# Down projection's weights cast on the way into SBUF in loop three, without their DRAM to DRAM casts

### What is the reference?

```python
h = _rmsnorm(x, norm_pre_mix)
m, new_conv, new_hg = _mixer(h, conv_prefix, hg_state, mem_k, mem_v, ...)   # three gated branches, then w_out
x = x + _rmsnorm(m, norm_post_mix)
h = _rmsnorm(x, norm_pre_ffn)
f = silu(einsum('bld,df->blf', h, w_ffn_gate)) * einsum('bld,df->blf', h, w_ffn_up)   # d_ff = 2816
f = einsum('blf,fd->bld', f, w_ffn_down)
x = x + _rmsnorm(f, norm_post_ffn)
```

### What does the change do?

Six of the 36 casts of the list, those of the down weights, go. The six list steps in p3's tiles are dropped, so the steps of the sample group and of loop two keep their number. `wfd` is loaded by GpSimd's DMAs straight from the float32 `w_late`, cast on the way, behind the same two waits; SyncE's 11 loads from `b_late` go. SyncE's wait for the last cast now names the last gate and up piece.

```diff
-            ffn = [("ffn", c) for c in range(O_FGU, N_LATE, 4096)]
+            ffn = [("ffn", c) for c in range(O_FGU, O_FD, 4096)]
...
-                        c1 = min(k + 4096, N_LATE)
+                        c1 = k + 4096
...
-                        to_bf16(2 if tt % 2 else 1)
+                        if G.gi < 3:
+                            to_bf16(2 if tt % 2 else 1)
...
                 root(("x", ti), 1.0 / 1024, EPS)
+            pool.wait_ge(*tr_done.at("h2", 16))
+            pool.wait_ge(*x1_out[0].at(16))
+            for i in range(11):
+                pool.dma_start(out=wfd[:, 2 * i:2 * i + 2, :], in_=w_late[:, O_FD + 2048 * i:O_FD + 2048 * i + 2048].rearrange("p (k e) -> p k e", k=2)).then_inc(*wd_in.up(i))
             for ti in range(17):
                 root(("F", ti), 1.0 / 1024, EPS)
...
-                            sp.wait_ge(*bf_done["ffn"].at(N_LATE - 2048))
+                            sp.wait_ge(*bf_done["ffn"].at(O_FD - 4096))
...
             w3_load(5)
-            sp.wait_ge(*tr_done.at("h2", 16))
-            sp.wait_ge(*x1_out[0].at(16))
-            for i in range(11):
-                sp.dma_start(out=wfd[:, 2 * i:2 * i + 2, :], in_=b_late[:, O_FD + 2048 * i:O_FD + 2048 * i + 2048].rearrange("p (k e) -> p k e", k=2)).then_inc(*wd_in.up(i))
             h2_store(SG)
```

### What did one profiled run look like?

How to read it: one execution, slowest core, us unless ns; L and a number is a source line. 1 busy time by engine, 2 the same in 40 slices (tenths; PEclk the granted TensorE clock), 3 DMA queues, 4 the chain that set the end, 5 groups by cost and what they waited for, 6 DMA issues and landing times.

```text
span 1438.1 us, 23474 instructions; the slowest of 8 cores (1415.8 to 1438.1 us)
## 1 busy us (share of the span) xinstructions
PE 1254.9 (87%) x8220; PEld 629.6 (44%) x8220; DVE 662.6 (46%) x1017; ACT 511.7 (36%) x1087; POOL 249.1 (17%) x373
## 2 busy tenths in 40 slices
PE   1797987897987634999998998799999999999997
PEld 0344434444445433444443444444444444444455
DVE  5736866877966445345545555431221122132122
ACT  3337647657556453223323333331111111111111
POOL 5404414424424123001111101100000000000000
PEclk9899989999998755899999999999999999999999
DMA  9984974947837999925565131695020030030020
GB/s 203 180 146 76 145 118 81 162 97 124 158 77 110 159 286 308 357 70 153 114 133 160 58 104 49 209 344 200 30 88 1 18 130 0 1 117 30 1 96 31
DMA packets 47518, 176.96 MB, mean 123 GB/s; under 512 B 12251, under 2 KB 13275, under 8 KB 37405
## 3 DMA queue, kind: packets, MB, share of 16 engines
q0 software_dynamic: 11520, 55.06, 25.6%
q1 hardware_dynamic: 35885, 120.42, 24.9%
HBM read 182.86 MB, written 77.20 MB: 181 GB/s over the span
## 4 chain that ended last, share of the span: by engine, by line
PE 70%; DMA 9%; DVE 7%; issue 6%; ACT 5%; POOL 2%; DVEq 0%; SPq 0%; ACTq 0%; POOLq 0%
PE Q L477 55%; PE Q L873 11%; DMA br_d<-arena 3%; PE Q L603 2%; DMA h_d<-arena 1%; DMA arena<-w1q 1%; DMA arena<-b_kt 1%; ACT arena L1062 1%; DMA o_nhs<-arena 1%; ACT arena L900 1%; DMA x_d<-arena 1%; DMA arena<-x_all 1%; DVE arena L1345 1%; DVE arena L1436 1%; DVE arena L1457 1%
## 5 line engine op out<-in xcount | busy, mean ns | idle before, releaser
L477 PE MATMUL Q<-arena 128*128 128x512 bf16 (+3 forms) x5096 | 946.6, 347 | 95.3 <-DMA arena<-w1q 10.6
L477 PEld LDWEIGHTS Q<-arena 128*128 128x128 bf16 x5096 | 460.7, 101 | 576.9 <-issue 142.8
L1618 DVE TENSOR_TENSOR arena<-arena,Q 128x512 bf16<-128x512 f32 (+1 forms) x110 | 66.8, 608 | 262.6 <-PE Q L477 260.6
L1629 POOL TENSOR_SCALAR stat<-stat 128x1 f32<-128x1 f32 x70 | 19.0, 271 | 829.1 <-ACT arena L900 828.0
L873 PE MATMUL Q<-arena 128*128 128x512 bf16 x748 | 162.3, 379 | 0.0
L1247 ACT ACTIVATE arena<-Q 128x512 f32<-128x512 f32 (+1 forms) x110 | 58.7, 533 | 282.8 <-PE Q L477 278.7
L1205 ACT ACTIVATE arena<-Q 128x512 f32<-128x512 f32 (+1 forms) x120 | 63.3, 533 | 172.6 <-PE Q L477 160.6
L1571 DVE SCALAR_TENSOR_TENSOR arena<-arena,Q 128x512 f32<-128x512 f32 (+1 forms) x120 | 71.0, 605 | 91.7 <-PE Q L477 73.0
L873 PEld LDWEIGHTS Q<-arena 128*128 128x128 bf16 x748 | 73.2, 98 | 88.0
L900 ACT ACTIVATE arena<-Q 128x1024 bf16<-128x1024 f32 x34 | 34.8, 1023 | 161.6 <-PE Q L873 118.9
L1600 DVE SCALAR_TENSOR_TENSOR arena<-Q,stat,gA 128x1024 f32<-128x1024 f32 x17 | 21.8, 1283 | 111.1 <-POOL stat L1631 111.1
(11 more groups left out here) (174 smaller groups left out, 1082.0 us busy)
## 6 DMA issues: line engine op xcount, KB each, us to landing
b_late<-w_late POOLq DMA_DIRECT2D x27, 1024.0 KB, 16.0
arena<-x_all SPq DMA_DIRECT2D x34, 512.0 KB, 5.0
arena<-b_late SPq DMA_DIRECT2D x10, 1024.0 KB, 12.5
arena<-b_late SPq DMA_DIRECT2D x8, 1152.0 KB, 19.1
x_d<-arena SPq DMA_DIRECT2D x17, 512.0 KB, 5.8
arena<-x_d SPq DMA_DIRECT2D x17, 512.0 KB, 3.3
y<-arena SPq DMA_DIRECT2D x17, 512.0 KB, 2.6
arena<-b_late SPq DMA_DIRECT2D x13, 512.0 KB, 17.6
```

Source lines behind the costliest of these rows:

```text
L477: ins = pe.matmul(out, lhsT=a, rhs=b, start=(start and i == 0), stop=(stop and i == n - 1))
L1618: dve.tensor_tensor(act3(j)[:, 0:G.W], sg3(j % 2)[:, 0:G.W], bank(2 * (j % 2) + 1)[:, 0:G.W], op=ALU.mult).then_inc(*act_ready.up(G.name, j))
```

### What were the times without the change?

| what | us |
| --- | --- |
| time before, median of 3 runs | 1435.05 (1430.71 to 1438.78) |
| the profiled execution, its slowest core (core 3) | span 1438.1 |
| spans of the eight cores | 1415.8 to 1438.1 |
| TensorE busy, of the span | 1254.9 (87%) |
| TensorE busy from 490 to 580 us, three stretches of 30 us | 13.74, 11.67, 17.99 |
| share of the DMA engines in use from 460 to 490, 490 to 520, 520 to 550, 550 to 580 us | 1.00, 0.91, 0.99, 1.00 |
| what they moved there, GB/s | 144, 222, 317, 305 |
| SyncE issues the 11 loads of `wfd` | 954.88 to 969.55 |
| first gate and up matmuls of loop three without a gap | from 951.92 |
| first down projection's matmuls | from 1017.53 |

### What did the forecast say?

Full DMA engines were taken to bound loop one's passage to the sample group, TensorE the kernel from 952 us. The store wait's 8 to 12 us plus overlapping gains made about 13 us, giving 1422 us, 1408 to 1437 in eight of ten cases.

### Faster or slower?

Change in run time: -0.65%.

The changed kernel takes 1427.69 us (median of 20 runs) against 1438.94 us for the kernel before (20 runs). Seven of the 20 runs before and one of the 20 after took 1484 us or more, in a slower state of the chip; without them, as in every number over runs that follows, the two medians are 1435.05 and 1427.58 us. The ratio is 0.9935, with a 95% interval of 0.9920 to 0.9951. In the two profiled executions the slowest core went from 1438.1 to 1428.4 us, and the mean span of the eight cores from 1427.5 to 1412.8 us, 14.7 us less.

What follows compares the result with a forecast made beforehand.

Steps and rivals of the forecast that it cites:

- TensorE's gaps: Loop one, 494 and 503 us: gaps of 4.61 and 5.32 us may be instructions coming late through the DMA engines.
- The wait for the branch store: Loop one, before the sample group's keys: 16.74 us of waiting falls to an estimated 5 us, bringing back 8 to 12 us.
- the overlap: Loop one: the gain from TensorE's two gaps, 4.61 and 5.32 us, overlaps with the 8 to 12 us from the store wait.
- The price per cast: Casting queue: 25.6% of 1438.1 us for 55.06 MB, or 6.7 us of all engines per MB.
- the backlog: Loop one: six casts of 1.05 MB, about 42 us, fill the DMA engines from 450 to 490 us.
- The sum: Loop one: all gains together, about 13 us off.
- the state store: Loop one: part of its 14.04 us on the chain comes back, overlapping with the 8 to 12 us gain.
- TensorE busy less than half of the time: Loop one, around 443 to 580 us: DMA engines are full while TensorE works less than half of the time.
- the stretch from 510 us on: Loop one, sample group: the stage's own traffic fills the engines and only starts earlier.
- Kept in loop two: Loop two: the about 13 us off loop one are kept, as loop two is bound by TensorE.
- Loop three: Down weights issued at 955 us, landed near 1002, needed at 1017; no stall on most cores, a microsecond or so in sum.
- the float32 reads of eight cores would halve the rate: Loop three: weights at 1030 to 1040 us, stall 13 to 23 us; 1447 us if loop one gives little; slower 0.09.

### Why was the prediction right, and where its steps missed?

**Main cause.** Six DRAM to DRAM casts left the stretch in which loop one passes to the sample group. There they had shared the DMA engines with SyncE's stores and loads, packet for packet, so that the 512 KB store of a branch output (`br_d`), for which GpSimd's first load of the sample group's keys waits, took 17.9 us in place of 3.5 us. TensorE's gaps in the sample group's convolution shrank at the same time. From this convolution's start to the first key load the cores took 21.4 us before and 6.4 us after, on average. Moving those casts to loop two, with the down weights loaded as before, gave the whole gain (ratio 0.988, loop one's end from 572.1 to 555.7 us); the direct load alone gave none (ratio 1.001); the same six casts, all issued behind the last prompt tile, made the kernel 2.2% slower than before.

**The time.** The forecast was 13 us off, to 1422 us, within 1408 to 1437 us; the kernel took 1427.69 us, and the ratio says 9.3 us off (0.0065 x 1435). In the two profiled executions the mean core gained 14.7 us and the slowest 9.7 us. On the slowest core the way from the convolution to the end of loop one fell by 8.3 us (85.4 to 77.1), against 13.4 us on average (86.7 to 73.3). Cores enter this stretch up to 14 us apart in either kernel (478.8 to 492.1 us before, 479.2 to 493.0 after), and the slowest of the profiled runs are among the late ones. Part of this may be the draw of two executions: the slowest core stood 10.6 us above the mean of the cores before and 15.6 us after, where it is 12.5 us on average of the runs of either kernel that have all cores on record. Why the whole kernel gained less than the mean core is not shown.

**The wait for the branch store.** That GpSimd's keys would no longer wait long for this store was forecast to bring 8 to 12 us, with some 5 us left. The store landed in 3.5 us, and the wait fell from 16.74 to 5.47 us on the slowest core and from 18.6 to 3.5 us on average, now ended by the convolution on seven of eight cores. Right, and on average more than forecast, for the reason in the next paragraph. The store was held up not by the casts alone but also by SyncE's own four state loads, which stood ahead of it on the same queue and took 36.5 us in the median to land beside the casts, and 6.1 us without them.

**TensorE's gaps.** Of the two gaps of 4.61 and 5.32 us in and behind the convolution the prediction said that instructions coming late through the same DMA engines were a possible reason, and that the gaps overlap with the store's gain. They shrank to 1.55 and 1.94 us: from the convolution's start to the first transpose behind it the cores took 16.7 us before and 7.7 us after, and before, an instruction packet went through the DMA engines some 3 us before each gap ended. The step that failed is the overlap. The key load came some 9 us after the convolution's end (502.94 to 511.65 us on core 3); with the store alone in time it would still have waited for the late convolution. By this reading the 15 us are some 9 us from the store and some 6 from the shorter convolution (12.0 us before, 5.5 after, on average), which neither gives alone; no run separates the two. The gaps go with the casts in the other kernels too: 4.61 and 5.32 us again with all six casts behind the last prompt tile, 1.60 and 1.91 us with them moved to loop two. That late instruction packets cause the gaps was argued from the traces and not tested by itself.

**The price per cast.** The prediction took 6.7 us of all engines per MB from the whole span, and counted it as time that passes. From 480 to 500 us, beside SyncE's transfers, the casts moved 2.09 MB in 20 us, 9.6 us per MB, with 77.7% of the engines' time; so the backlog lasted past 500 us, and not to 490 us. This is the mis-sized term. With all six casts behind the last prompt tile it was 10.8 us per MB, and the same price had led to a forecast of 5 to 10 us for that kernel, where 32 us were measured.

**The sum.** The 13 us are 8 to 12 us for the wait and a rest for which the prediction gives no row. Loop one ended 14.5 us earlier on average of the cores. That this is near 13 is in part luck, as the overlap was taken too large and the gain of the state store, below, did not come. The prediction also had TensorE busy less than half of the time from 443 us on; from 443 to 490 us it was busy 35.3 of 47 us, and less than half only from 490 to 580 us (43.4 of 90 us).

**The state store.** Of the 14.04 us that SyncE's store of the sample group's states (`o_nhs`) stood on the chain, a part was to come back. None did: it is 14.73 us after. Behind the key loads the engines are full with the stage's own traffic, as the prediction said of the stretch from 510 us on, and the way from the key load to the end of loop one went from 65.3 to 66.9 us.

**Kept in loop two.** That the gain of loop one would be kept was right: 434.8 and 434.0 us from the end of loop one to the first down projection.

**Loop three.** The forecast was 47 us from issue to the last landing, and no stall. On the slowest core it was at most 47.6 us from the first issue (945.15 to 992.8 us), with the first down projection at 1007.35 us and no gap before it. That the float32 reads of eight cores would halve the rate, which would have made the kernel slower, did not come about.

### What carries over to other kernels?

Look at when a background transfer runs before you look at how many bytes it moves: here three casts early enough to be through when SyncE's transfers came cost nothing that could be measured, and the six casts issued just ahead of them, all behind the last prompt tile, cost 32 us. Where large-packet casts and short stores or loads share the DMA engines, count packets by queue in that stretch; here equal counts went with unequal times, 0.87 us for a cast's packet and 0.22 us for one of SyncE's, and the short transfers came late. Put casts where TensorE is bound by itself and nothing waits for a landing, as in loop two here: moving them there, and nothing else, gave the whole gain.

### What did the runs show of the hardware that was not expected?

Two queues that both had work moved nearly the same number of packets in 20 us, 287 and 291, and with all six casts behind the last prompt tile 245 and 246, although one took four times the engines' time. The direct load in loop three does it again: 267 and 267 packets from 980 to 985 us, at 96.9% and 9.9% of the engines' time.

SyncE's own issuing also slowed under the casts. Its 16 small stores of the convolution's state were issued in 16.68 us before, 8.62 us after, and 30.24 us with all six casts at the end; the timelines of SyncE of the three kernels, in this order:

```profile
493.51 16.68 SPq L1876 DMA_DIRECT2D o_ncs<-arena  x16
```

```profile
494.46 8.62 SPq L1881 DMA_DIRECT2D o_ncs<-arena  x16
```

```profile
499.64 30.24 SPq L1876 DMA_DIRECT2D o_ncs<-arena  x16
```

What SyncE issues next in each of them, the state loads, comes that much later.
